# Scores of a sliding-window attention: one product per key head on 64 rows of TensorE's array

## The diff under test

The keys are stored once, 128 partitions by 256 columns, without zeros. Each product takes the 64 rows of one key head and 256 columns, and the two heads of a tile write into two different banks; the tile of the queries picks the bank's half. VectorE reads the scores from where they now lie. GpSimd copies half as many elements to shift the keys, and scales them in one instruction.

```diff
--- before.py
+++ after.py
@@ -772,7 +772,7 @@
         v_tok, att = sb("v_tokens", [P, 4, P]), sb("att", [P, 4, P])
         state = [sb(f"state{i}", [P, 2, P]) for i in range(2)]
         rstd = sb("rstd_dv", [P, 4, P])
-        kz, v_win = sb("k_window", [P, 2, 2 * WIN]), sb("v_window", [P, 2, P])
+        k_win, v_win = sb("k_window", [P, 2 * WIN]), sb("v_window", [P, 2, P])
         p = sb("probs", [P, 4, 2 * WIN])
         p_t = sb("probs_turned", [P, 2, 4, P])
         o_win = sb("o_window", [P, 4, P])
@@ -820,7 +820,7 @@
                 store(sp, i, pair, slot, 1, N_MIX)
                 if more:
                     sp.wait_ge(S["vb_turned"].sem, S["vb_turned"].count(i + 1))
-                    sp.wait_ge(S["kz_ready"].sem, S["kz_ready"].count(i + 1))
+                    sp.wait_ge(S["k_win_ready"].sem, S["k_win_ready"].count(i + 1))
                     sp.wait_ge(S["scores1_full"].sem, S["scores1_full"].count(i + 1))
                     load_window(i + 1)
                 if isinstance(i, int) and i == 0:
@@ -852,7 +852,7 @@
 
         @block.gpsimd
         def _(pool):
-            for zeroed in (kz, v_win, qz, qez, kdz, att, state[0]):
+            for zeroed in (k_win, v_win, qz, qez, kdz, att, state[0]):
                 nc.gpsimd.memset(zeroed[:], 0.0).then_inc(S["zeroed"].sem, 1)
             nc.gpsimd.memset(ones[:], 1.0).then_inc(S["zeroed"].sem, 1)
             nc.gpsimd.memset(eps[:], EPS).then_inc(S["zeroed"].sem, 1)
@@ -864,20 +864,15 @@
                 pool.wait_ge(S["zeroed"].sem, S["zeroed"].count(10))
                 if (due := S["scores1_full"].count(i)) is not None:
                     pool.wait_ge(S["scores1_full"].sem, due)
-                if (due := S["kz_ready"].count(i)) is not None:
-                    pool.wait_ge(S["kz_ready"].sem, due)
-                nc.gpsimd.tensor_copy(kz[:, :, 0:WIN], kz[:, :, WIN:2 * WIN]).then_inc(S["kz_shifted"].sem, 1)
-                pool.wait_ge(S["kz_shifted"].sem, S["kz_shifted"].count(i + 1))
+                if (due := S["k_win_ready"].count(i)) is not None:
+                    pool.wait_ge(S["k_win_ready"].sem, due)
+                nc.gpsimd.tensor_copy(k_win[:, 0:WIN], k_win[:, WIN:]).then_inc(S["k_win_shifted"].sem, 1)
+                pool.wait_ge(S["k_win_shifted"].sem, S["k_win_shifted"].count(i + 1))
                 pool.wait_ge(S["swa_in"].sem, S["swa_in"].count((i + 1) * 16))
-                nc.gpsimd.tensor_tensor(kz[0:HALF, 0, WIN:], swa[0:HALF, 4], key_scale[0:HALF], ALU.mult
-                                        ).then_inc(S["kz_low_half"].sem, 1)
-
-                pool.wait_ge(S["kz_low_half"].sem, S["kz_low_half"].count(i + 1))
-                nc.gpsimd.tensor_tensor(kz[HALF:, 1, WIN:], swa[HALF:, 4], key_scale[HALF:], ALU.mult
-                                        ).then_inc(S["kz_ready"].sem, 1)
+                nc.gpsimd.tensor_tensor(k_win[:, WIN:], swa[:, 4], key_scale[:], ALU.mult).then_inc(S["k_win_ready"].sem, 1)
 
                 pool.wait_ge(S["zeroed"].sem, S["zeroed"].count(10))
-                pool.wait_ge(S["kz_ready"].sem, S["kz_ready"].count(i + 1))
+                pool.wait_ge(S["k_win_ready"].sem, S["k_win_ready"].count(i + 1))
                 if (due := S["ow1_full"].count(i)) is not None:
                     pool.wait_ge(S["ow1_full"].sem, due)
                 if (due := S["vb_ready"].count(i)) is not None:
@@ -1004,7 +999,7 @@
                 for t in range(2):
                     for kv in range(2):
                         last = v.scalar_tensor_tensor(p[:, 2 * t + kv], rel[:], slope(kv * 4 + 2 * half + t),
-                                                      b_s[t][:, kv * 256:(kv + 1) * 256], ALU.mult, ALU.add)
+                                                      b_s[kv][:, t * 256:(t + 1) * 256], ALU.mult, ALU.add)
                 last.then_inc(S[f"s{half}_ready"].sem, 1)
 
             def maximum(half, i):
@@ -1144,8 +1139,12 @@
                 project_block(pg, ws, h_hi, h_lo, b_gemm[(slot + b) % 2], i, slot, b)
 
             def scores(half, i):
+
                 for t in range(2):
-                    last = mm(b_s[t][:], swa[:, 2 * half + t], kz[:].rearrange("p k c -> p (k c)"), start=True, stop=True)
+                    for kv in range(2):
+                        rows = slice(kv * HALF, (kv + 1) * HALF)
+                        last = mm(b_s[kv][:, t * 256:(t + 1) * 256], swa[rows, 2 * half + t], k_win[rows], start=True, stop=True,
+                                  tile_position=(kv * HALF, 0))
                 last.then_inc(S[f"scores{half}_full"].sem, 1)
 
             def turn_p(half, i):
@@ -1182,7 +1181,7 @@
                 if (due := S["ow1_read"].count(i)) is not None:
                     pe.wait_ge(S["ow1_read"].sem, due)
                 nc.tensor.transpose(b_w[:, 0:P], swa[:, 5], ident[:]).then_inc(S["vb_turned"].sem, 1)
-                pe.wait_ge(S["kz_ready"].sem, S["kz_ready"].count(i + 1))
+                pe.wait_ge(S["k_win_ready"].sem, S["k_win_ready"].count(i + 1))
                 if (due := S["pt1_read_a"].count(i)) is not None:
                     pe.wait_ge(S["pt1_read_a"].sem, due)
                 if (due := S["pt1_read_b"].count(i)) is not None:
```

## The program it belongs to

```python
q_b = q_b.reshape(B, L, SWA_KV_HEADS, SWA_GROUP, SWA_HD)      # 2 key heads, 4 query heads each, 64
k_b = k_b.reshape(B, L, SWA_KV_HEADS, SWA_HD)
# per block of 128 queries, keys of the block before and of its own (256):
s = jnp.einsum('...qkgd,...skd->...kgqs', q, k).astype(jnp.float32) * (SWA_HD ** -0.5)
s = jnp.where(mask, s - slopes * rel, -jnp.inf)
m = jnp.maximum(jnp.max(s, axis=-1, keepdims=True), sink)
p = jnp.exp(s - m)
denom = jnp.sum(p, axis=-1, keepdims=True) + jnp.exp(sink - m)
o = jnp.einsum('...kgqs,...skd->...qkgd', p / denom, v)
```

## Baseline

| | |
|---|---|
| median of 3 runs | 3070.52 us (3069.92 to 3071.05) |
| profiled execution, its span | 3068.38 us, 3066.5 us |
| TensorE matmul busy | 2860.5 us (93%) |
| VectorE, ScalarE, GpSimd busy | 1666.7 us (54%), 1225.2 us (40%), 512.6 us (17%) |
| TensorE busy from 700 to 800 us | 99.28 us, granted clock 1.00 |
| scores' matmuls (L1148) | 128 records, 513.0 to 1090.4 us, median 592 ns each |

### Its profile

How to read it: one execution, slowest core, us unless ns; L and a number is a source line. 1 busy time by engine, 2 the same in 40 slices (tenths; PEclk the granted TensorE clock), 3 DMA queues, 4 the chain that set the end, 5 groups by cost and what they waited for, 6 DMA issues and landing times. The chain is left out here.

```text
span 3066.5 us, 46307 instructions
## 1 busy us (share of the span) xinstructions
PE 2860.5 (93%) x16294; PEld 2736.0 (89%) x16294; DVE 1666.7 (54%) x2541; ACT 1225.2 (40%) x2135; POOL 512.6 (17%) x661
## 2 busy tenths in 40 slices
PE   4899998999999977989977999999999998999997
PEld 3899997888888867989866999999999998999997
DVE  6300002666666654225667788778877764544453
ACT  4211112444444423225535445545554543443432
POOL 5555300111111101212220000000011110010100
PEclk9999999999999978999997999999999998999999
DMA  3477522332333345545464444444434425544442
GB/s 127 176 258 255 189 75 80 94 90 89 88 90 92 95 136 188 168 151 183 138 218 160 156 171 172 163 166 171 166 127 170 171 99 193 171 152 133 134 152 79
DMA packets 228267, 451.28 MB, mean 147 GB/s; under 512 B 23296, under 2 KB 179520, under 8 KB 214336
## 3 DMA queue, kind: packets, MB, share of 16 engines
q1 hardware_dynamic: 221840, 403.99, 39.0%
q0 software_dynamic: 6336, 46.14, 4.1%
HBM read 330.80 MB, written 120.41 MB: 147 GB/s over the span
## 5 line engine op out<-in xcount | busy, mean ns | idle before, releaser
L495 PE MATMUL bank<-x_hi_ffn,pair_hi_ffn 128*128 128x346 f32 (+1 forms) x1848 | 596.0, 322 | 11.2 <-DVE x_lo_ffn L482 7.3
L496 PE MATMUL bank<-x_hi_ffn,pair_lo_ffn 128*128 128x346 f32 (+1 forms) x1848 | 595.7, 322 | 0.0
L497 PE MATMUL bank<-x_lo_ffn,pair_hi_ffn 128*128 128x346 f32 (+1 forms) x1848 | 595.1, 322 | 0.0
L137 PE MATMUL bank<-h_hi_sb,w_hi_sb 128*128 128x416 f32 x1400 | 512.8, 366 | 15.9 <-POOL h_lo_sb L253 15.2
L139 PE MATMUL bank<-h_lo_sb,w_hi_sb 128*128 128x416 f32 x1400 | 495.1, 354 | 0.0
L138 PE MATMUL bank<-h_hi_sb,w_lo_sb 128*128 128x416 f32 x1400 | 493.4, 352 | 0.0
L424 ACT ACTIVATE pair_hi_ffn<-pair_raw 128x512 fp32r<-128x512 f32 x448 | 280.7, 628 | 272.9 <-PE bank L497 269.8
L495 PEld LDWEIGHTS bank<-x_hi_ffn,pair_hi_ffn 128*128 128x128 f32 x1848 | 350.5, 190 | 13.7 <-DVE x_lo_ffn L482 8.6
L496 PEld LDWEIGHTS bank<-x_hi_ffn,pair_lo_ffn 128*128 128x128 f32 x1848 | 349.5, 189 | 0.0
L428 DVE TENSOR_TENSOR pair_lo_ffn<-pair_raw,pair_hi_ffn 128x512 fp32r<-128x512 f32 x448 | 307.0, 688 | 78.0 <-ACT pair_hi_ffn L424 64.4
L497 PEld LDWEIGHTS bank<-x_lo_ffn,pair_hi_ffn 128*128 128x128 f32 x1848 | 349.3, 189 | 0.0
(11 more groups left out here) (289 smaller groups left out, 4417.0 us busy)
## 6 DMA issues: line engine op xcount, KB each, us to landing
pair_raw<-w_ffn_sums SPq DMA_DIRECT2D x64, 1024.0 KB, 6.6
pair_raw<-w_ffn_in SPq DMA_DIRECT2D x64, 768.0 KB, 4.4
z<-z_stage_sb SPq DMA_DIRECT2D x175, 208.0 KB, 1.9
w_raw_out<-w_ffn_out SPq DMA_DIRECT2D x60, 512.0 KB, 3.5
src_raw_out<-act SPq DMA_DIRECT2D x55, 416.0 KB, 4.2
x_pre_sb<-w_ffn_in POOLq DMA_DIRECT2D x22, 1024.0 KB, 5.5
w_ffn_sums<-x_pre_sb POOLq DMA_DIRECT2D x22, 1024.0 KB, 4.6
w_raw_sb<-w_in SPq DMA_DIRECT2D x35, 512.0 KB, 4.2
```

The source lines that it names most:

```text
L137: pe.matmul(out, w_hi, x_hi, start=first, stop=False)
L495: pe.matmul(out, w_hi, x_hi, start=k == 0 and q < 4, stop=False, skip_group_check=True)
L496: pe.matmul(out, w_lo, x_hi, start=False, stop=False, skip_group_check=True)
L497: last = pe.matmul(out, w_hi, x_lo, start=False, stop=k == 3, skip_group_check=True)
```

## A guess before measuring

TensorE was taken to bound the attention phase, over 99% busy. The second half's 16 x 0.85 = 13.6 us, less some loss between fp32 passes, left about 12 us: 3058 us predicted, range 3051 to 3072.

## Measured

The edit hardly moved the run time (-0.22%).

The changed kernel took 3063.68 us, median of 12 runs, against 3070.38 us of 12 runs of the kernel before beside them: 6.7 us less, ratio 0.9978 (95% interval 0.9969 to 0.9987). One of the 12 runs was disturbed (11651.86 us); without it the median is 3063.66 us. The prediction was 3058 us, 3051 to 3072.

What follows compares the result with a forecast made beforehand.

Steps and rivals of the forecast that it cites:

- the row halves overlap: Scores on TensorE: 64-row products work two at once, so a half window's scores take about 1.0 us, 0.85 us less.
- the first half's gain is swallowed: TensorE ahead of L1197, which needs qz: the first half's 0.85 us turns into a longer wait.
- the second half's gain is kept: Second half's scores, for which VectorE sat 1.11 us: their 0.85 us is kept, 16 x 0.85 = 13.6 us.
- passes that must follow each other: Passes of one fp32 product in the scores: some loss, bringing 13.6 us down to about 12 us.
- Storage and GpSimd: GpSimd's shorter copies of the keys lie off the path; no gain was counted for them.
- The strongest way to the other side: Scores: row halves don't overlap; eight loads and starts for four cost about 0.2 us a half, mostly kept; about 3076 us.

## Looking back

### Why the prediction held, and where its size was off

**The main cause of the measured outcome.** The change took 6.7 us off (3070.38 to 3063.68 us) because two 64-row products of different key heads run side by side on TensorE. Of the two halves in which each window makes its scores, only the second lies where that time is kept, and there about half of it is paid back at the borders between full-height and 64-row products. With the new products in the second half alone the kernel took 3063.29 us; with them in the first half alone 3069.12 us, both beside 3069.49 us of the kernel before.

**That the row halves overlap: right.** The prediction took this from products on 64 columns of the array, which cost half as much each as full-width ones. A half's scores went from 1.88 us to 1.13 us. With both heads' products put on the same 64 rows they took 1.99 us and the kernel 3077.82 us. So it is the overlap and not the smaller row count that saves. The Trainium skill, "TensorEngine Tiling (Array Packing)", Key Properties, says that different tiles can do loads and matmuls in parallel; the 1.13 us against 1.99 us agree. The Trainium skill, "TensorEngine Tiling (Array Packing)", Gotcha 1: PSUM Pressure, says that different row tiles can't access the same bank at the same time; the change gives each head a bank of its own, and no run here put both into one.

**That the first half's gain is swallowed: right.** The prediction read from the timeline that TensorE already stood 0.23 us ahead of the recurrence's product for qz (the scaled queries of the recurrence), which VectorE makes on a chain that doesn't depend on how long the scores take. After the change it stands 0.67 us, and the product comes 7.58 us into the window as against 7.57 us before. The proof is the pair of kernels in which VectorE makes qz first and adds the bias to the first half's scores only then: the change is then worth 13.9 us (3064.36 to 3050.47 us) instead of 6.7 us.

**That the second half's gain is kept: right.** VectorE's wait for those scores fell from 1.11 us to 0.47 us, and every later product of the window came earlier. The period of a window fell from 37.06 us to 36.63 us.

**The size of that gain: the term that was mis-sized.** The prediction forecast 12 us less and 6.7 us came, about half. Its range of 3051 to 3072 us also held the time of no change at all (3070.38 us), so that the time fell inside says little. The prediction kept 0.85 us in each of 16 windows, less a little for passes that must follow each other, about 12 us. Measured were 0.43 us in each, 6.9 us. The scores themselves are only 0.75 us shorter, since the first weights now load in the open inside their time: that takes 0.11 us, and without it the row would be 1.02 us, just the 1.0 us that the prediction had (four pairs of 0.215 us and a tail of 0.16 us). The larger part was not in the sum at all: going from full-height products to 64-row products costs 0.10 us and coming back costs 0.22 us (0.53 us less from the scores to the next attention product, where the scores are 0.75 us shorter). 0.75 - 0.10 - 0.22 = 0.43 us. With the 0.11 us inside the row the borders take 0.43 us, half of the overlap's gain. The passes of one product, which the prediction feared, cost nothing that can be seen: eight records of 256 columns take the time of four.

**Where the border's cost lies.** At both borders TensorE's weight load is no longer ahead of the matmul that needs it. With both heads on one row half, where nothing overlaps, the second half still paid 0.10 us at the start, 0.11 us inside the scores' row and 0.20 us behind it, and the whole kernel was 8.3 us slower than before. The Trainium skill, "TensorEngine Tiling (Array Packing)", Key Properties, says that a change of the tiling mode drains TensorE; the loads in the trace of the changed kernel fit that, 0.17 us of idle ahead of the first half's first load and 0.33 us ahead of the projection's. Whether the array is drained, or the load is only kept from being made early, no run here tells apart.

```profile
775.12 0.73 PEld L1146 LDWEIGHTS bank<-k_window_sb,swa_z_sb 64*128 64x128 f32 x8 [0.17 <-issue]
776.18 0.19 PEld L137 LDWEIGHTS bank<-h_hi_sb,w_hi_sb 128*128 128x128 f32 x1 [0.33 <-issue]
```

**Storage and GpSimd: right to leave them out.** With the doubled key window kept and only the second half's products changed, the gain was the same within the measurement (ratio 0.998 as against 0.9978) and the period the same 36.63 us.

**The strongest way to the other side.** It was named as no overlap, with 3076 us. The kernel in which overlap was made impossible took 3077.82 us, so the price of that case was nearly right, but by luck. The prediction gave it to eight loads and starts in place of four, 0.2 us a half. In the run the borders cost 0.41 us a half, and the first half lost only 0.2 us of it since TensorE stood there before; eight records in a row take no longer than four of twice the columns, but for the 0.11 us of the first load.

### What to carry to other kernels

Before you count a shorter stretch as a gain, find the next wait on the same engine behind it and ask what its chain starts from: here the chain to qz starts at the window's first products, the decay logits, so nothing saved between the two could come through until VectorE's order was changed. When small products are put on parts of the array, pair them so that neighbours lie on different parts, and charge each entry and exit: 0.32 us together here, 43% of the 0.75 us that one group of eight records saved. A TensorE wait of 0.2 us that looks harmless in the profile marks a place where a later gain of 0.75 us will stop.

### What the runs showed of the hardware beyond what was expected

- The cost of a border between full-height and 64-row products: 0.10 us and 0.11 us on entering, 0.20 to 0.22 us on leaving. The kernel before shows the like at the products on 64 columns. Its weight loads between full-width and 64-column products:

```profile
789.93 0.85 PEld L1212 LDWEIGHTS bank<-v_tokens_sb,k_end_turned_sb 128*64 128x64 f32 x16 [0.17 <-issue]
790.96 0.41 PEld L1220 LDWEIGHTS bank<-att_sb,v_tokens_sb 128*128 128x128 f32 x3 [0.17 <-issue]
```

  The same 0.17 us of idle stands ahead of the first load on either side. What these borders cost in time no run here measured, but the rows were there to be read before the forecast.

- Float32 products leave two records each, and two records of one product on the same rows didn't hold up the product on the other rows: 1.13 us for eight records that start in pairs, 1.99 us for eight in a row.

- The 0.16 us ahead of the turned probabilities (0.17 us before) stayed the same in every kernel, whether the product with qz came early or late. TensorE reaches them 5.10 us after it starts to turn the recurrence's keys (L1202, right behind the product with qz) each time (781.43 to 786.53 us with qz made early, 783.81 to 788.91 us before): the chain to them runs through that turning, ScalarE's copy of it and the exponentials behind the copy, so it moves along with TensorE. ScalarE's copy in the kernel before waits for just this, and its exponentials stand behind it in its order:

```profile
784.23 0.77 ACT L902 ACTIVATE k_end_turned_sb<-bank 64x256 f32<-64x256 f32 x2 [2.80 <-PE bank L1202]
```
